# Taking out the matrix products that nobody reads, in a two-block transformer kernel

### What is the reference?

```python
def first_block(x, mem, ...):
    for l in range(DEPTH):                      # DEPTH = 2
        mix = token_mixing(x, mem, ...)
        x = layer_norm(DN_ALPHA * x + mix, ln1_g[l], ln1_b[l])
        ffn = moe(x.reshape(B * S, D), w_router, router_bias, w1[l], w3[l], w2[l])
        x = layer_norm(DN_ALPHA * x + ffn.reshape(B, S, D), ln2_g[l], ln2_b[l])
    return x

def route(x2, w_router, router_bias):
    scores = sigmoid(x2 @ w_router)             # 256 x 16
    ...                                         # best group of 4 experts, the best 2 in it
    return expert_idx, w

def moe(x2, ...):
    ...                                         # tokens sorted by expert, in blocks
    h = silu(xb @ w1[e]) * (xb @ w3[e])
    return h @ w2[e]                            # weighted and added up per token
```

### What does the change do?

The helper that issues the unread products is removed, with all its calls: 8, 2 and 10 products in each layer's routing, 5 before each layer's first dispatch, 8 at the start of the second layer, and 11 at the start of the second block. The helper's wait for a free bank goes too; the real work that follows it waits for the same bank.

```diff
-        def pe_busy(products):
-
-            i, free = loose.next_free()
-            pe.wait_ge(*free)
-            for _ in range(products):
-                matmul(psum[:, i, 0:S], ident, upto[:, 0, :], True, True)
-
...
             if l:
-                pe_busy(8)
                 pe_turn_x(l, 0, [x_normed.at(l - 1, 2 + b) for b in range(TB)])
             cut(0)
...
         def tensor_route(l):
             E = N_EXPERTS
-            pe_busy(8)
             pe_turn_x(l, 1, [x_normed.at(l, b) for b in range(TB)])
-            pe_busy(2)
             i, free, full = loose.take(("router", l), router_opened.at(l))
...
             last.then_inc(full, 1)
-            pe_busy(10)
             i, free, full = loose.take(("order", l), slots_made.at(l, 0))
...
             if 0 in steps:
-                pe_busy(5)
                 pe_dispatch(l, 0)
...
-            if l == 0:
-                pe_busy(11)
             if l:
```

### What does the profiler show before the change?

How to read it: one execution, slowest core, us unless ns; L and a number is a source line. 1 busy time by engine, 2 the same in 40 slices (tenths; PEclk the granted TensorE clock), 3 DMA queues, 4 the chain that set the end, 5 groups by cost and what they waited for, 6 DMA issues and landing times. The chain is left out here.

```text
span 1646.8 us, 22888 instructions
## 1 busy us (share of the span) xinstructions
PE 1584.4 (96%) x9612; PEld 1215.1 (74%) x9612; DVE 824.1 (50%) x1424; ACT 674.3 (41%) x1067; POOL 12.4 (1%) x25
## 2 busy tenths in 40 slices
PE   7999999999988999999999998999999999999999
PEld 6998997444434889999643443778999987899998
DVE  7676666210105567656511110777655558665554
ACT  5456543111113445554211111566554456745443
POOL 1000000000000000000000000000000000000000
PEclk9999999999999999999999999999999999899999
DMA  7552549899998444355899999532555544245552
GB/s 290 178 178 105 203 179 359 324 389 422 418 421 328 142 173 154 118 192 229 324 390 410 420 418 421 197 109 97 178 185 199 179 158 153 100 154 188 196 179 103
DMA packets 57359, 393.70 MB, mean 239 GB/s; under 512 B 6476, under 2 KB 6476, under 8 KB 13084
## 3 DMA queue, kind: packets, MB, share of 16 engines
q1 hardware_dynamic: 54720, 380.30, 60.4%
q0 software_dynamic: 2384, 10.54, 1.8%
q10 hardware_dynamic: 144, 1.30, 0.2%
HBM read 391.07 MB, written 1.05 MB: 238 GB/s over the span
## 5 line engine op out<-in xcount | busy, mean ns | idle before, releaser
L1805 DVE TENSOR_TENSOR ring_rounded<-ring_sb,ring_rounded 128x2048 fp32r<-128x2048 f32 (+3 forms) x180 | 385.8, 2154 | 203.8 <-ACT ring_rounded L1403 203.4
L1403 ACT ACTIVATE ring_rounded<-ring_sb 128x2048 fp32r<-128x2048 f32 (+3 forms) x180 | 322.6, 1805 | 182.1 <-PE psum L637 150.3
L637 PE MATMUL psum<-xT_hi_rounded,ring_rounded 128*128 128x256 f32 x1920 | 348.5, 283 | 0.0
L637 PEld LDWEIGHTS psum<-xT_hi_rounded,ring_rounded 128*128 128x128 f32 x1920 | 298.9, 192 | 0.7
L637 PE MATMUL psum<-ring_rounded,region_rounded 128*128 128x512 f32 x1184 | 287.5, 392 | 0.0
L637 PE MATMUL psum<-xT_lo_rounded,ring_rounded 128*128 128x256 f32 x960 | 274.2, 286 | 0.5 <-DVE ring_rounded L1805 0.5
L637 PE MATMUL psum<-ring_sb,region_sb 128*64 128x512 f32 x1168 | 260.5, 595 | 13.4 <-DMA ring_sb<-in_weights 11.6
L637 PEld LDWEIGHTS psum<-ring_rounded,region_rounded 128*128 128x128 f32 x1184 | 220.9, 188 | 46.4
L637 PE MATMUL psum<-ring_rounded,xT_hi_rounded 128*128 128x512 f32 (+4 forms) x832 | 230.6, 355 | 11.9 <-DVE ring_rounded L1805 10.1
L637 PEld LDWEIGHTS psum<-ring_sb,region_sb 128*64 128x64 f32 x1168 | 81.1, 137 | 180.1 <-issue 159.4
L637 PEld LDWEIGHTS psum<-xT_lo_rounded,ring_rounded 128*128 128x128 f32 x960 | 183.8, 191 | 3.4 <-issue 2.5
(11 more groups left out here) (252 smaller groups left out, 1318.1 us busy)
## 6 DMA issues: line engine op xcount, KB each, us to landing
ring_sb<-in_weights SPq DMA_DIRECT2D x294, 1024.0 KB, 6.3
region_sb<-in_weights SPq DMA_DIRECT2D x16, 1024.0 KB, 12.4
xT_hi_sb<-in_weights SPq DMA_DIRECT2D x14, 1024.0 KB, 14.0
xT_lo_sb<-in_weights SPq DMA_DIRECT2D x14, 1024.0 KB, 14.8
ring_sb<-in_weights SPq DMA_DIRECT2D x16, 768.0 KB, 4.4
ring_sb<-in_weights SPq DMA_DIRECT2D x8, 584.0 KB, 11.9
ring_sb<-in_weights SPq DMA_DIRECT2D x4, 536.0 KB, 5.4
region_sb<-in_pool_band POOLq DMA_DIRECT2D x2, 1024.0 KB, 5.9
```

Source lines behind the costliest of these rows:

```text
L637: return nc.tensor.matmul(dst, lhsT, rhs, start=first, stop=last, skip_group_check=True)
L1403: nc.scalar.activation(rounded(piece.hi), piece.raw, ACT.Copy).then_inc(hi_made, 1)
L1805: nc.vector.tensor_tensor(rounded(piece.raw), piece.raw, reread(piece.hi), ALU.subtract).then_inc(lo_made, 1)
```

### How long did it take before?

| | |
|---|---|
| median of 3 runs | 1649.69 us (1649.27 to 1652.38) |
| the profiled execution | 1648.24 us, its span 1646.8 us |
| PE busy | 1584.4 us (96%) |
| VectorE (DVE) busy | 824.1 us (50%) |
| ScalarE (ACT) busy | 674.3 us (41%) |
| granted PE clock, mean | 0.992 of full |
| PE in the chain that ended last | 31% of the span |
| moved by DMA | 393.70 MB, mean 239 GB/s |

### Faster or slower?

Run time stayed within half a per cent, up by 0.41%.

| | before | products removed |
|---|---|---|
| median, 6 runs each | 1650.74 us (1649.27 to 1652.38) | 1656.73 us (1655.84 to 1661.47) |
| the profiled execution | 1648.24 us, span 1646.8 us | 1661.47 us, span 1659.9 us |

The ratio is 1.0041, with a 95% interval of 1.0028 to 1.0053: 5 to 9 us slower. The profiled execution of the changed kernel is the slowest of its six, so its trace shows how the time is lost, and more of it than the median has.

What follows compares the result with a forecast made beforehand. Where the change acts, TensorE waits for VectorE and does not bound the kernel. Half clock costs 13.0 us, less about 1 us given back and perhaps 1 behind VectorE or the weights: 1661 us, 11 above, range 1654 to 1668.

Steps and rivals of the forecast that it cites:

- The products lie in waits and give back almost nothing: All 69 products: about 30 us of TensorE time go, nearly none on the path, as TensorE waits for VectorE.
- The idle 1.43 us: TensorE's idle time for VectorE after a stretch filled with products, 1.43 us, given with another of 0.73 us.
- The clock falls to half and the work behind each wait is slow: Without filler TensorE idles some 4 to 5 us at each place; work behind runs at 1.2 GHz, 13.0 us in all.
- a shorter filler: Second layer's start, before the change: shorter filler and two idle gaps, clock at half, back only about 3.3 us later.
- The first layer's routing: First layer: second transposes +0.9 us, router +2, ranking's small products +0.3, dispatch +2.3; 5.5 us in all.
- less what was to be given back: Ten products ahead of the first dispatch end just where VectorE delivers the selection; removal returns 0.1 to 0.3 us per layer.
- The second layer's routing: Second layer: half clock on the same work costs 4.5 us, since the transposes were slow already.
- The second block's start: Half clock costs 2.5 us at the second block's start, where nothing was lost before, and 0.5 at the second layer's.
- The weight stream hides nothing of the routing: Experts' weight stream hides none of the routing: its slots are full and wait for the first products.
- The sum: Whole kernel: 1661 us, 11 above the kernel before, range 1654 to 1668; slower by over 0.2% at 86%.

Runs made afterwards that it cites:

- the second comparison: All 69 unread products removed, timed once more against the kernel before: 1658.73 us (5 runs) against 1649.48, ratio 1.0057 (1.0043 to 1.0070).
- The second trace of the same kernel: Trace from timing the kernel with all unread products removed once more, against the kernel before: span 1657.8 us, median 1658.73 us.

### Why was the prediction right in direction and mechanism, and too high in its sum?

The main cause of the measured outcome is the clock of TensorE on the routing's work in both layers of the first block. With only the routing's and the dispatch's unread products (the filler) taken out the kernel took 1657.46 us against 1649.48 before (ratio 1.0052, 1.0038 to 1.0066); with only those at the second layer's and the second block's start taken out, 1649.57 (1.0004, 0.9993 to 1.0015). With all 69 instructions kept in place, but each shrunk to 16 by 16 columns so that TensorE hardly works in the waits, it took 1657.6 us, as slow as without them (1658.73 in the same comparison).

*The products lie in waits and give back almost nothing.* Right in sum: some 30 us were taken from TensorE, and the kernel got slower. The products ahead of the dispatch, ten records of five products, were to give back 0.1 to 0.3 us per layer. In the first layer they had held up the dispatch by 0.55 us, and that was given back. But VectorE needs the ranking's small products before it builds the selection, and at half clock they delayed it by 0.63 us, where 0.3 were forecast for them. So from these small products to the dispatch it is 2.83 us after and 2.75 before. The two misses cancel, which is luck. The idle 1.43 us that the forecast read as standing behind the filler stands behind the first transposes; behind the filler it was 1.16.

*The clock falls to half and the work behind each wait is slow.* Right, and shown from three sides: the granted clock (0.50 to 0.63 in the stretches where it was 1.00), the records (transposes 1.97 us in place of 1.09, dispatch 5.5 to 6.6 in place of 4.1), and the shrunk products. The Trainium skill, page "TensorE: Matmul & The Clock Gate", section "Part 1: The HAM clock gate", names these two levels, 1.2 GHz when idle and 2.4 when busy; the traces agree, with 0.50 and 1.00 granted. The same page gives a price under "Terms": time at half clock, times one half. Summed over windows of 2 us, the clock was at half for 27.2 us in the trace before and 92.1 in the one after, so by the page's rule the estimate is 32 us; the medians say 6.0, and 9.3 in the second comparison. The measurement decides: much of the time at half clock is idle time, and only slow work that something waits for costs time. One reason in the forecast does not hold: it put the fall at the second layer's start, with all products in place, down to a shorter filler. That filler is eight products, as many as stand ahead of the transposes in both layers' routings. In the first of these the clock held (transposes 1.09 us), in the second it fell (1.97). Why stays open.

*The first layer's routing, forecast at 5.5 us.* The trace has 5.5 us: second transposes 0.7 (forecast 0.9), router 2.3 (2), ranking 0.15 (0.3, less what was to be given back), dispatch 2.3 (2.3). The second trace of the same kernel has 4.7, because the length of the slow stretch varies.

*The second layer's routing, forecast at 4.5 us.* Mis-sized: it is 3.1 us in both traces. The second transposes lost nothing, as forecast, since they took 1.97 us already before. The router's stretch lost 1.5 (forecast 2), the ranking 0.1 (0.3) and the dispatch 1.5 (2.3). The forecast let the half clock last over the whole of this work; in the trace after it came back within it: the first 15 of the router's 24 products took 0.41 us each and the last 8 took 0.28, and in the 3 us ahead of the first expert product the granted clock was 0.88.

*The second block's start, forecast at 2.5 us, and the second layer's, at 0.5.* This is the step that failed. Together they were to bring 3.0 us; with only these products out the medians differ by 0.1 us, and the interval ends at 2.5. The forecast had put the slower transposes (+0.9) on the path. They are not: the first projection began 2.68 us after the second transposes without the filler and 2.69 with it, since ScalarE's and VectorE's copies of x set that time. Only the projection's first products were slower, for about 3 us; in that trace its first 48 products took 12.63 us against 11.53. In the two traces with all products removed the same stretch lost 1.1 and 0.3 us. And it lost 1.2 and 1.0 in two traces in which the eleven products were in place and only products of the routing were out, so not even this is clearly their doing. The second layer's start lost 0.9 and 1.0 us in the two traces with all removed (0.5 forecast) and nothing in the trace with only the starts bare. Whether any of it is there in the median stays open.

*The weight stream hides nothing of the routing.* Right for the most part. The first layer's expert stage was shorter by 0.3 and 1.0 us in the two traces of the full removal and by 1.3 with the shrunk products, so up to a third of that layer's loss came back; in the second layer it was shorter by 0.3 in one trace of the full removal and longer by 0.5 in the other. With only the starts' products out, 1.3 of the 1.9 us that the first layer's routing had lost by a fall of the clock, with all its products in place, came back there.

*The sum.* Forecast 1661, that is 11 above; measured 6.0 above (interval 5 to 9), and 9.3 in the second comparison (7 to 12). Taking out the routing's products alone brought 8.0 of the 10.0 forecast, the starts' about none of 3.0. The baseline may be part of it, too. The forecast was made from one trace of the kernel before, whose mean granted clock was 0.992. In the 15 runs of that kernel beside these experiments the median is 0.990, the fastest run (1646.47 us) has 0.994 and the slowest (1654.35 us) 0.987. So its usual run has some 6 us more at half clock than that trace (an estimate: 0.002 of 1648 us, times two, as good as the rounding of these figures), and less was left to lose. Where it falls in those runs stays open, since they left no trace.

### What carries over to other kernels?

Unread products in TensorE's waits cost nothing where they end before the awaited data comes, and can be worth more than nothing: here each routing lost about 4 us without them. Where they run on past that moment they delay the real work: the five ahead of the first layer's dispatch held it up by 0.55 us. Whether fewer there would keep the clock was not tried. Price such a filler by the work that follows the wait, at half speed, and count only work whose end another engine or the next stage waits for; half of the added time at half clock (64.9 us in the traces) would be 32 us here, three to five times the 9.3 and 6.0 measured. And look at the median of several runs: single traces of one kernel differ by a microsecond or two from where the clock happened to fall.

### What did the runs show of the hardware that was not expected?

The clock is not a function of the program alone. The same eight transposes, behind the same filler and the same gaps, took 1.09 us in the trace before, 1.50 with only the ranking's and the dispatch's filler out, and 1.97 with only the starts' filler out; in the second layer it was 1.97 before and 1.09 with the ranking's filler out (the stage to the scores 9.32 and 8.59 us). At 20 to 30 us, with PE busy all the time, the granted clock was 1.00 in one trace of the kernel without the products and 0.83 in the other; just before, PE had waited for VectorE, 1.7 us in the one and 1.9 in the other. The Trainium skill, page "TensorE: Matmul & The Clock Gate", section "Part 1: The HAM clock gate", calls the count of slow products at a start run-variable for one kernel; these two traces show the like in the middle of a kernel.

A fall can also come far from the change. Some 30 us into the second layer the same products ran at full clock in the trace before and at half in both traces with all products removed, which lost 1.3 us each. It fell there in all five traces in which the ranking's and the dispatch's products were out or shrunk, 1.3 to 1.6 us each, and in none of the three in which they were kept, though that work lies more than 200 us earlier. Why is not shown.
